# Weight low parts on VectorE in three and five shared slots, and the two scan stages in one block

## The edit

Four things:
- **Low parts by DVE.** `split_weight_low` moves from POOL's program to DVE's (88 instructions), and so do the `x_lo` of the six blocks behind the first. In the first stage it stands ahead of the convolution of a tile's last unit; later behind it, at the convolution's place. POOL keeps the front half of block 0, `x_own`'s low part, the inversions and the decay arguments.
- **Raw and low part share a slot.** `w_raw` and `w_lo` are two names of one buffer (`low_ring`), three in the first stage (`LOW_FIRST`), five later (`LOW`); the difference is written over the raw tile. A load waits until PE has done the tile that was in the slot, and for the landing of the load before it on the same semaphore, no longer for a low part. It is issued three tiles ahead in the first stage and four later (before: three and five).
- **One block for both scan stages.** `stage_beside` and `stage_own` return one function an engine, and each engine runs the second straight behind the first. The third stage's new buffers lie elsewhere, and a matmul unit of the third stage waits for the bank of the unit two before it.
- **The order at the join.** SP stores lt first, then waits for all rows, then loads v; the pool's weights are loaded two steps later.

```diff
-RAW_BEFORE = [[b for b in range(t) if raw_slot(b) == raw_slot(t)] for t in range(len(TILES))]
+LOW_FIRST, LOW = 3, 5
+def low_slot(t):
+    return t % LOW_FIRST if t < N_TILES_FIRST else (t - N_TILES_FIRST) % LOW
...
+def low_ring(nc, sh, scope, slots):
+    for n in slots:
+        with nc.sbuf_tensor(f"w_raw{n}", [P, KT, P], F32) as raw:
+            sh.w_raw.append(raw)
+        sh.w_lo.append(scope.enter_context(nc.sbuf_tensor(f"w_lo{n}", [P, KT, P], F32R)))
...
-def split_weight_low(pool, sh, t):
-    pool.wait_ge(sh.w_hi_done, t + 1)
-    pool.tensor_tensor(sh.w_lo[weight_slot(t)][:, :, :], sh.w_raw[raw_slot(t)][:, :, :], sh.w_hi[weight_slot(t)][:, :, :].bitcast(F32),
-                       ALU.subtract).then_inc(sh.w_lo_done, 1)
+def split_weight_low(dve, sh, t):
+    dve.wait_ge(sh.w_hi_done, t + 1)
+    dve.tensor_tensor(sh.w_lo[low_slot(t)][:, :, :], raw_weight(sh, t), sh.w_hi[weight_slot(t)][:, :, :].bitcast(F32),
+                      ALU.subtract).then_inc(sh.w_lo_done, 1)
...
 def load_weight(sp, a, sh, t):
-    if RAW_BEFORE[t]:
-        sp.wait_ge(sh.w_lo_done, RAW_BEFORE[t][-1] + 1)
+    if t >= 2:
+        sp.wait_ge(sh.w_in[t % 2], t // 2 * 16)
+    if LAST_IN_LOW[t] is not None:
+        sp.wait_ge(sh.unit_ps, LAST_UNIT[LAST_IN_LOW[t]] + 1)
...
+def store_lt(sp, sh, sc, e):
+    for d in range(2):
+        sp.wait_ge(sc.lt_done, lane(e + 1, d))
+        sp.dma_start(sh.l_rows[e % 2][lane_heads(d), 0:P * P].rearrange("u (p c) -> p u c", c=P), sc.lt[e % 2][d][:, :, :]
+                     ).then_inc(sc.lt_stored[d], 16)
-def step_loads(sp, sh, sc, n, fill):
+def step_loads(sp, sh, sc, n, fill, rows_stored=()):
     e, g = n + 1, n + 2
+    if rows_stored:
+        store_lt(sp, sh, sc, e)
+        for stored, count in rows_stored:
+            sp.wait_ge(stored, count)
...
@@ stage_first, VectorE
                 for r, units in enumerate(rounds):
                     if r < NB:
                         scale(r)
+                    if r in (0, 1):
+                        split_weight_low(dve, sh, r)
...
+                        if LAST_UNIT[UNITS[u].tile] == u:
+                            split_weight_low(dve, sh, UNITS[u].tile + 2)
                         convolve(dve, sh, u, row[u % NROW], acc[u % NACC][:, :])
+                        if r < NBS and i == lead(r):
+                            low(r)
@@ stage_beside, VectorE
+                for j in convolved[i, q]:
+                    conv(j)
+                    t = UNITS[first_unit + j].tile
+                    if LAST_UNIT[t] == first_unit + j and t + RING < len(TILES):
+                        split_weight_low(dve, sh, t + RING)
@@ stage_own, SyncE
+        def sync_own(sp):
+            for i, n in enumerate(STEPS_OWN):
+                if i == 2:
+                    sp.dma_start(sh.pool_map, a["pool_w"]).then_inc(map_in, 16)
...
+                step_loads(sp, sh, sc, n, fill, () if i else sh.rows_stored)
@@ build
+                with nc.Block() as block:
+                    @block.sync
+                    def _(sp):
+                        beside[0](sp)
+                        own[0](sp)
...
```

More of the change, by code:

```diff
@@ L902, in step_loads @@
     if is_step(e):
-        for d in range(2):
-            sp.wait_ge(sc.lt_done, lane(e + 1, d))
-            sp.dma_start(sh.l_rows[e % 2][lane_heads(d), 0:P * P].rearrange("u (p c) -> p u c", c=P), sc.lt[e % 2][d][:, :, :]
-                         ).then_inc(sc.lt_stored[d], 16)
+        if not rows_stored:
+            store_lt(sp, sh, sc, e)
         for d in range(2):
@@ L1664, in flip_sums, with tensor_beside, sums @@
+        def tensor_beside(pe):
+            def sums(i, n, part):
+                first, last = squared[i][0], squared[i][-1]
+                units = squared[i][:4] if part == 0 else squared[i][4:]
+                pe.wait_ge(sq_done, square_of[last] + 1)
+                if n >= 1:
                     pe.wait_ge(sc.joined, lane(n * NL, 0))
+                for j in units:
                     for c in range(CH):
-                        at = FLIP_AT + c * H
-                        last = pe.matmul(sc.B[0][:, at:at + H], sh.const("flip"),
-                                         sh.sumsq_k[:, FWD + CH - 1 - c, :], start=True, stop=True)
@@ new lines, in sums, with flip_sums @@
+                        at = (square_of[j] - square_of[first]) * CH + c
+                        ins = pe.matmul(sc.B[0][:, at:at + 1], sq[:, squared[i].index(j), c * P:(c + 1) * P],
+                                        sh.const("ones")[:, 0:1], start=True, stop=True)
+                        if j == last and c == CH - 1:
+                            ins.then_inc(sums_done, 1)
+            def flip_sums(n):
+                pe.wait_ge(placed, N_PAIRS)
+                pe.wait_ge(sc.joined, lane(n * NL, 0))
+                for c in range(CH):
+                    at = FLIP_AT + c * H
+                    last = pe.matmul(sc.B[0][:, at:at + H], sh.const("flip"),
+                                     sh.sumsq_k[:, FWD + CH - 1 - c, :], start=True, stop=True)
+                last.then_inc(flipped, 1)
```

576 lines of the change are left out of this document (271 added, 305 removed).

## The computation

```python
h = rmsnorm(x, norm_w)
proj = h @ w_in                        # 1024 x 6176: u_p, z_p, q, k, v, z_d, gate logits
y_pool = pool_mixer(u_p, pool_w, pool_scale) * silu(z_p)
qkv = silu(depthwise_conv(proj[qkv], conv_w))          # 5 taps, centred
# per head and direction: chunked gated delta rule over all tokens
lmat = strict_lower((k * beta) @ k.T * decay)
tinv = inverse(eye + lmat)
v_new = tinv @ (v * beta) - (tinv @ (k * beta * exp(gc))) @ state
o = (q * exp(gc)) @ state + (q @ k.T * decay) @ v_new
state = state * exp(g_last) + (k * exp(g_last - gc)).T @ v_new
y = concat(y_pool, head_rmsnorm(o_f + o_b) * silu(z_d)) @ w_out
out = rmsnorm(x + y, final_norm_w)
```

## The kernel as it stood

| | |
|---|---|
| median of three runs | 1128.56 us (1123.24 to 1133.4) |
| the profiled execution | 1124.73 us |
| its span on the slowest core (5), first to last instruction | 1122.9 us |
| spans of the eight cores | 1101.7 to 1122.9 us |
| mean granted TensorE clock, core 5 | 0.942 |

### Its profile

One profiled execution on the slowest core, in us unless ns is written; L12 is line 12 of the kernel. 1 busy time (PEld: TensorE's weight loads), 2 busy tenths in 40 slices (PEclk: granted clock), 3 DMA queues, 4 the chain that ended last, 5 costly groups with the idle time before them and its releaser, 6 DMA issues. The chain is left out here.

```text
span 1122.9 us, 21970 instructions; the slowest of 8 cores (1101.7 to 1122.9 us)
## 1 busy us (share of the span) xinstructions
PE 971.3 (86%) x8110; PEld 906.3 (81%) x8110; DVE 755.5 (67%) x1488; ACT 639.4 (57%) x1440; POOL 502.7 (45%) x713
## 2 busy tenths in 40 slices
PE   2799799979786998999999898988778988899887
PEld 1688688879785997988999897888778877889765
DVE  3889878789744577887777595687845453553584
ACT  4677677337454565666777576576535544434662
POOL 2344444111247543675366457445726656651010
PEclk9899989989977898999999998999979998899899
DMA  6644333222364455445653565565464465532562
GB/s 187 173 121 137 110 86 90 77 71 81 88 155 117 135 163 142 133 132 149 170 155 93 171 193 150 159 176 135 116 205 129 129 198 130 147 112 70 169 222 96
DMA packets 176138, 153.66 MB, mean 137 GB/s; under 512 B 56080, under 2 KB 143520, under 8 KB 175008
## 3 DMA queue, kind: packets, MB, share of 16 engines
q1 hardware_dynamic: 150128, 138.23, 43.3%
q10 hardware_dynamic: 25904, 14.03, 4.1%
HBM read 115.23 MB, written 36.99 MB: 136 GB/s over the span
## 5 line engine op out<-in xcount | busy, mean ns | idle before, releaser
L227 POOL TENSOR_TENSOR w_lo<-w_raw,w_hi 128x1024 fp32r<-128x1024 f32 x88 | 214.5, 2440 | 345.1 <-ACT w_hi L221 343.5
L268 DVE SCALAR_TENSOR_TENSOR be_acc<-own_raw,vecs_sb,be_acc 128x256 f32<-128x256 f32 x288 | 214.9, 750 | 31.4 <-ACT be_acc L256 23.6
L268 DVE SCALAR_TENSOR_TENSOR fi_acc<-fi_row,vecs_sb,fi_acc 128x256 f32<-128x256 f32 x256 | 177.8, 705 | 35.5 <-ACT fi_acc L256 28.4
L248 PE MATMUL bank<-fi_x_hi,w_hi 128*128 128x260 f32 x512 | 153.1, 299 | 3.7 <-POOL fi_x_lo L540 3.4
L248 PE MATMUL bank<-fi_x_hi,w_lo 128*128 128x260 f32 x512 | 148.7, 290 | 0.0
L248 PE MATMUL bank<-fi_x_lo,w_hi 128*128 128x260 f32 x512 | 148.6, 290 | 0.0
L248 PE MATMUL bank<-x_late_hi,w_hi 128*128 128x260 f32 x384 | 116.6, 304 | 18.9 <-POOL w_lo L227 10.5
L221 ACT ACTIVATE w_hi<-w_raw 128x1024 fp32r<-128x1024 f32 x88 | 93.7, 1064 | 53.2 <-DMA w_raw<-in_w_tiles 53.2
L248 PE MATMUL bank<-x_own_hi,w_hi 128*128 128x272 f32 (+1 forms) x384 | 115.8, 302 | 7.8 <-POOL w_lo L227 7.8
L248 PE MATMUL bank<-x_own_lo,w_hi 128*128 128x272 f32 (+1 forms) x384 | 115.6, 301 | 0.0
L248 PE MATMUL bank<-x_late_lo,w_hi 128*128 128x260 f32 x384 | 114.9, 299 | 0.0
(11 more groups left out here) (236 smaller groups left out, 2287.5 us busy)
## 6 DMA issues: line engine op xcount, KB each, us to landing
w_raw<-in_w_tiles SPq DMA_DIRECT2D x88, 512.0 KB, 4.3
sc_k<-kvq_rows SPq DMA_DIRECT2D x36, 256.0 KB, 4.3
sc_dmat<-gc_rows SPq DMA_DIRECT2D x36, 256.0 KB, 5.8
l_rows<-sc_lt SPq DMA_DIRECT2D x36, 256.0 KB, 5.3
sc_tm<-t_rows SPq DMA_DIRECT2D x36, 256.0 KB, 4.7
sc_v<-kvq_rows SPq DMA_DIRECT2D x36, 256.0 KB, 6.6
kvq_rows<-be_acc ACTq DMA_DIRECT2D x69, 128.0 KB, 3.4
kvq_rows<-fi_acc SPq DMA_DIRECT2D x64, 128.0 KB, 3.4
```

The source lines that it names most:

```text
L227: pool.tensor_tensor(sh.w_lo[weight_slot(t)][:, :, :], sh.w_raw[raw_slot(t)][:, :, :], sh.w_hi[weight_slot(t)][:, :, :].bitcast(F32), ALU. ...
L248: last = pe.matmul(bank[:, 0:width], w[:, k, :], v[:, k, part], start=(m == 0), stop=(m == 3 * KT - 1))
L268: dve.scalar_tensor_tensor(acc, row[:, at + tap:at + tap + OWN], sh.conv(x.block, tap, CONV_TILE[x.kind] + x.h), acc, ALU.mult, ALU.add).t ...
```

## Timing with the edit

The edit saved 3.9% of the run time.

The changed kernel takes 1084.25 us in the median of four runs (1081.22 to 1086.46), the kernel before beside it 1125.9 us: a ratio of 0.9613, 95% interval 0.9572 to 0.9653. The forecast was 1068 us with a range of 1040 to 1102. The direction and the range held, two of the stages' terms were far off; the gain is 38 us between the two profiled executions and 44 us by the ratio, instead of 57. In some executions the cores of one die show a lower granted clock and take longer: ratios with an interval leave these out, medians don't, and e6 and e7, most of whose executions are such, are judged by cores 0 to 3. Where median and ratio differ, the ratio is the better number.

The account below looks back on a forecast made before the run. TensorE was taken as the bound, with idle time and slow clock to win. Stage terms -10 - 5 - 20 - 13 - 15 = -63 us, +6 for DVE's instructions, took 1124.7 to 1068 us; 8-in-10 range 1040 to 1102.

Parts of the forecast that it names:

- What bounds the kernel: Whole kernel: TensorE is the bound wherever fed; its idle time, about 150 us, and slow clock can be won.
- Low parts on DVE: POOL loses 214.5 us; DVE gains 122.4 us and gets 106 back from taps: net +16 us, between -10 and +122.
- First stage: Less waiting for late silu and squares behind late taps: -10 us, between -25 and +25.
- Start of the second stage: SP's wait at tile loads and a low part inside the inversion go: -5 us, between -2 and -12.
- Rest of the second stage: Shorter inversion chain removes waits for `sc_x_odd` and `w_lo` and slow clock: -20 us, between -32 and +5.
- The join: Between second and third stage: one block and lt stored at once end TensorE's 12.49 us stand: -13 us, -5 to -15.
- Third stage: Waits for `w_lo` and `sc_x_odd` and slow clock shrink: -15 us, between -4 and -24.
- +6 for DVE's new instructions: Cost in the sum for DVE's 88 new instructions ahead of ones that TensorE waits for: +6 us.
- it all pays: Rival, all stages: waits behind POOL and their slow clock go whole, DVE stays ahead: 1028 us, chance 0.13.
- The lock moves along: Rival, scan stages: DVE's low parts hold the inversions as POOL's did: 1088 us, chance 0.17.
- Only the join: Rival: one block and the join's order give -13 us, DVE's new work eats the rest: 1112 us, chance 0.10.
- DVE waits where POOL did: Rival: the first stage's 26 low parts hold DVE for ACT's high part, stopping taps: 1160 us, chance 0.05.

Follow-up runs that it names:

- e6: e2 with the two scan stages in two blocks again, as before the change: 1063.0 us; 0.939 of the kernel before on cores 0 to 3.
- e7: e2 with one more DVE instruction of the same size ahead of each of the scan stages' 62 low parts: 1104.99 us; 0.980 on cores 0 to 3.
- e8: Changed kernel with the first stage's low parts (26 tiles and the blocks of x) back on POOL: 1111.42 us, 0.9862 of the kernel before.
- e2: Changed kernel with SP loading scan-stage tiles five ahead instead of four, from the same place in its order: 1053.7 us, 0.9333 of the kernel before.
- e4: Changed kernel with the two scan stages in two blocks again, all else as changed: 1089.77 us, 0.9685 of the kernel before.
- e10: e2 with SP's order at the join put back as before the change, one block kept: 1058.82 us, 0.9337 of the kernel before.
- e9: e2 with each of the scan stages' 62 low parts replaced by a DVE copy, without the subtraction: 1035.73 us, 0.9166 of the kernel before.

## Afterwards

### Why the prediction was right in direction and 16 us off in size

- **What bounds the kernel**: right. TensorE's waits behind POOL were the lead in the scan stages, and they went.
- **Low parts on DVE**: right in kind, and on the safe side in size. The taps got back nearly all they had stood still, and other DVE instructions got shorter too, which the sum of +16 had not counted: the packing of lt, a copy with one input, fell from 26.9 to 17.7 us. DVE is 25 us less busy where +16 was the value.
- **First stage**: -15.4 for -10. Squares wait 4.5 instead of 12.2 us; the mean clock of the stage is 0.96 for 0.95. e8 shows that it came from the low parts' move, and its taps of 726 ns and squares of 10.2 us point to the way the prediction gave.
- **Start of the second stage**: -5.3 for -5.
- **Rest of the second stage**: -7.5 for -20. The waits named went, 20.8 to 3.9 us and 12.9 to 0 from 345 us on. The step that failed is "what is late next": it named DVE between two matmuls of a join, but next was the tile. It said that SP's tile loads would only stand until TensorE is through with a tile five back. They did (23.1 us in all), but SP stood for its own entry ahead of the load, the store of the inverse, 234.7 us in all (58.0 before, 179.0 in e2). The loads had come one tile nearer to their use, four ahead for five, and the text on the change says so; the prediction put no price on it. Nor did it name ACT's wait for tiles, which stood in the trace of the kernel before with 41.1 us. With the load five ahead (e2) the same stretch gives 30.0 us.
- **The join**: -8.8 for -13, -12.3 in e2. The stretch of 12.49 us is gone. The reasons were half right: the barrier is worth 8.4 to 8.7 us at the join (e4, e6), lt's store first nothing (e10).
- **Third stage**: -0.2 for -15, outside its own range of -4 to -24, and -16.5 in e2. The waits for `w_lo` and `sc_x_odd` went as said, and the same unforeseen wait, with slow clock behind it, took the gain back.
- **+6 for DVE's new instructions**: too small for what it priced. e7 and e9 give 0.4 to 0.6 us for each us of DVE in the scan stages. It didn't show in the sum as an error, since -20 and -15 for POOL's side were low by about as much: without late tiles these two stages give 46.5 us with DVE's price in them.
- **Rivals**: "it all pays" didn't come, but e2 lies between it and the forecast. "The lock moves along" is the nearest in time (1088), by luck: the inversions became shorter, though DVE's low parts do hold them, as below, and e2 gets the time back with those low parts in place. "Only the join" and "DVE waits where POOL did" didn't come as a whole. A part of the latter did: DVE stands 69 us at missing high parts. It was weighed in the first stage, where it had no cost, and not in the third, where a late tile made the high part late.
- **What would show it**: taps, `w_lo`, `sc_x_odd`, SP's wait for low parts and the missing idle stretch were as said. DVE is at 730, not 770 us. The clock, 0.944 for 0.96 or more, was the one sign that failed, and it pointed to the right thing: few long waits, each with half clock behind it.

### What to carry to other kernels

When a helper moves from one engine to another, its waits move with it: list what may be late ahead of it, here the tile, and who stands behind it on the new engine. A wait that costs little beside a longer one, as ACT's for tiles did before the change, is a candidate for the next bound. A change that takes a wait off a load and also shifts how far ahead the load is issued has two effects; the second needs a price, from the place of the load in its queue and what that queue waits for ahead of it. A hidden engine's busy share says little on the price of its time: adding and taking away a microsecond at the place in question (e7, e9) measures it.
